# Two squared-relu layers: the norm's row factor moved to the residual addition as its square, and the second tile's transposes moved inside the first tile's pass

**Profiler page.** The page is one execution under the profiler, slowest core; times in us unless marked ns, Lnnn a source line. Parts: engine busy times, 40 slices in busy tenths (PEclk is TensorE's granted clock), DMA queues, the critical chain, the costliest instruction groups (busy, mean ns, idle before and its releaser), DMA issues.

```text
span 907.5 us, 14202 instructions
## 1 busy us (share of the span) xinstructions
PE 877.6 (97%) x5833; PEld 798.3 (88%) x5833; DVE 534.6 (59%) x579; ACT 437.5 (48%) x581; POOL 40.0 (4%) x104
## 2 busy tenths in 40 slices
PE   4999999999999899999999999999999999999997
PEld 4987899999999799888999999989798899999996
DVE  4656555445445579577755555566865665555553
ACT  5366353443435477644644444445465454444441
POOL 3000000000000200311000000010000000000000
PEclk9999999999999899999999999999999999999999
DMA  9721256465455564246665555636301565555511
GB/s 314 290 94 59 81 174 200 164 197 195 164 193 177 194 222 146 93 131 180 204 215 185 185 187 185 186 120 219 110 1 47 186 226 191 186 185 185 185 46 46
DMA packets 99145, 148.59 MB, mean 164 GB/s; under 512 B 3986, under 2 KB 81362, under 8 KB 99106
## 3 DMA queue, kind: packets, MB, share of 16 engines
q1 hardware_dynamic: 97810, 143.50, 48.0%
q0 software_dynamic: 1264, 4.52, 1.6%
q10 hardware_dynamic: 32, 0.02, 0.0%
HBM read 146.97 MB, written 1.05 MB: 163 GB/s over the span
## 4 chain that ended last, share of the span: by engine, by line
PE 91%; DVE 4%; ACT 2%; POOL 1%; DMA 1%; issue 1%; DVEq 0%; POOLq 0%; ACTq 0%
PE bank L1501 27%; PE bank L1502 27%; PE bank L1503 27%; PE bank L2008 1%; PE bank L1985 1%; PE bank L1572 1%; DMA gain<-in_norm_mix 1%; ACT x_norm L571 1%; PE bank L1998 1%; PE bank L1975 1%; PE bank L1657 1%; PE bank L1669 1%; PE bank L1656 1%; DVE x_norm L977 1%; DVE w_lo L957 0%
## 5 line engine op out<-in xcount | busy, mean ns | idle before, releaser
L957 DVE TENSOR_TENSOR w_lo<-w_raw,w_hi 128x2048 fp32r<-128x2048 f32 (+1 forms) x134 | 302.3, 2263 | 151.0 <-ACT w_hi L543 151.0
L543 ACT ACTIVATE w_hi<-w_raw 128x2048 fp32r<-128x2048 f32 (+1 forms) x134 | 252.1, 1888 | 102.5 <-PE bank L1503 93.6
L1501 PE MATMUL bank<-xT_hi,w_hi 128*128 128x256 f32 (+1 forms) x1016 | 288.3, 284 | 0.0
L1503 PE MATMUL bank<-xT_hi,w_lo 128*128 128x256 f32 (+1 forms) x1016 | 287.4, 283 | 0.0
L1502 PE MATMUL bank<-xT_lo,w_hi 128*128 128x256 f32 (+1 forms) x1016 | 287.4, 283 | 0.0
L1501 PEld LDWEIGHTS bank<-xT_hi,w_hi 128*128 128x128 f32 (+1 forms) x1016 | 194.0, 191 | 3.9 <-issue 2.2
L1502 PEld LDWEIGHTS bank<-xT_lo,w_hi 128*128 128x128 f32 (+1 forms) x1016 | 194.1, 191 | 1.6
L1503 PEld LDWEIGHTS bank<-xT_hi,w_lo 128*128 128x128 f32 (+1 forms) x1016 | 194.0, 191 | 0.2
L1501 PE MATMUL bank<-w_hi,ff_hi 128*128 128x512 f32 x344 | 134.4, 391 | 0.0
L1502 PE MATMUL bank<-w_lo,ff_hi 128*128 128x512 f32 x344 | 134.3, 390 | 0.0
L1503 PE MATMUL bank<-w_hi,ff_lo 128*128 128x512 f32 x344 | 133.8, 389 | 0.0
(11 more groups left out here) (213 smaller groups left out, 698.1 us busy)
## 6 DMA issues: line engine op xcount, KB each, us to landing
w_raw<-in_ffn_w SPq DMA_DIRECT2D x64, 1024.0 KB, 5.3
w_raw<-in_ffn_w_gate_up SPq DMA_DIRECT2D x22, 1024.0 KB, 5.1
w_raw<-in_ab_w_in SPq DMA_DIRECT2D x12, 1024.0 KB, 5.3
w_raw<-in_ffn_w_down SPq DMA_DIRECT2D x11, 1024.0 KB, 4.9
w_raw<-in_swa_w_in SPq DMA_DIRECT2D x5, 1024.0 KB, 10.8
w_raw<-in_swa_w_out SPq DMA_DIRECT2D x4, 1024.0 KB, 8.1
w_raw<-in_ab_w_out SPq DMA_DIRECT2D x4, 1024.0 KB, 6.4
w_raw<-in_c_w_out SPq DMA_DIRECT2D x4, 1024.0 KB, 5.1
```

The lines of the kernel that those rows point to most:

```text
L543: act.activation(view(w_hi, ch), view(w_raw, ch), ACT.Copy).then_inc(S["hi_done"], 1)
L957: dve.tensor_tensor(view(w_lo, ch), view(w_raw, ch), view(w_hi, ch).bitcast(F32), ALU.subtract).then_inc(S["lo_done"], 1)
L1501: pe.matmul(out, sh, mh, start=first, stop=False)
L1503: return pe.matmul(out, sl, mh, start=False, stop=last)
```

**Starting point.**

- time, median of 3 runs: 909.53 us (908.79 to 910.07)
- the profiled execution: 909.24 us, span 907.5 us
- busy: PE, DVE, ACT, POOL: 877.6 us (97%), 534.6 (59%), 437.5 (48%), 40.0 (4%)
- granted TensorE clock, mean: 0.995 of full speed
- chain that ended last: PE 91%, DVE 4%, ACT 2%, POOL 1%, DMA 1%, issue 1%
- high split of a chunk on ACT (L543), mean of one: 1888 ns
- low split of a chunk on DVE (L957), mean of one: 2263 ns
- half a tile's squares on ACT (L571), mean of one: 627 ns, and 187 ns to read the sum
- PE idle on entering ffn2a: 0.4 us before the second tile's transposes, 0.7 us before its first matmul
- PE idle on entering ffn2b: 0.4 us and 0.8 us at the same two places

**Task.**

```python
def rms_norm_2(x, g):
    xf = x.astype(jnp.float32)
    y = xf * lax.rsqrt(jnp.mean(xf * xf, axis=-1, keepdims=True) + EPS)
    return (y * g.astype(jnp.float32)).astype(x.dtype)

# D_MODEL = 1024, D_FF_2 = 4096
def second_block(x, ...):
    for layer in range(DEPTH_2):          # two layers
        if layer % 2 == 0:
            x = x + ab_mixer(rms_norm_2(x, ab_norm[j]), ...)
        else:
            x = x + mla_mixer(rms_norm_2(x, c_norm[j]), ...)
        hf = rms_norm_2(x, ffn_norm[layer])
        x = x + jnp.square(jax.nn.relu(hf @ ffn_w1[layer])) @ ffn_w2[layer]
    return rms_norm_2(x, final_norm)
```

**Change tried.** In the two squared-relu phases the hidden layer is now fed with the residual times the gain, without the row factor r (`gained`). Since relu(r h)^2 = r^2 relu(h)^2 for r > 0, the factor enters as r^2 (`rsq`, a reciprocal on DVE) where the phase's output is added to the residual. The sums of squares for it are taken by ACT after the first hidden block, into a scratch area (`squares`), and GpSimd makes no factor for norms 4 and 6. PE's transposes of the second tile, which stood after tile 0's pass over the first chunk, stand inside it, ahead of its k = 5 (first half) and k = 7 (second half).

The changed parts of the DVE, ACT and PE programs:

```diff
@@ ACT
+                    aside = squares[:, t, HALF_D[j]] if n in DEFERRED else x_norm[:, t, HALF_D[j]]
+                    act.activation(aside, x_res[:, t, HALF_D[j]], ACT.Square, scale=DM ** -0.5,
                                    accum_out=ssq[:, t, j:j + 1]).then_inc(S["ssq_ready"], 1)
...
+            def enter_deferred(use, n, then):
+
+                for t in range(NT):
+                    transposed_high(use, t)
                 high_upto(then)
...
                 first_hidden_high("ff2_t", f + 1, "ff2_hi")
+                for t in range(NT):
+                    sum_squares((4, 6)[f], t)
                 high_upto(c[4].index + 1)
                 relu_square(f, c[1], 1, 1)
...
-            enter(3, 4, 0, c[2].index + 1)
+            enter_deferred(3, 4, c[2].index + 1)
             squared_relu(0, 2)
...
@@ GpSimd
-            norm((4, 0), (4, 1))
...
-            norm((6, 0), (6, 1))
             norm((7, 0), (7, 1))
@@ DVE
+                    if n - 1 in DEFERRED:
+                        ins = dve.scalar_tensor_tensor(out=x_res[:, t, d], in0=bank[4 + 2 * t + j][:], scalar=rsq[:, t:t + 1],
+                                                       in1=x_res[:, t, d], op0=ALU.mult, op1=ALU.add)
+                    else:
+                        ins = dve.tensor_tensor(x_res[:, t, d], x_res[:, t, d], bank[4 + 2 * t + j][:], ALU.add)
+                    ins.then_inc(S["resid_ready"], 1)
...
+            def gained(n, t, j):
+
+                d = HALF_D[j]
+                dve.wait_ge(S["gain_loaded"], 16 * (n + 1))
+                dve.wait_ge(S["resid_ready"], 4 * additions[n] + 2 * t + j + 1)
+                dve.tensor_tensor(x_norm[:, t, d], x_res[:, t, d], gain[:, n % 2, d], ALU.mult).then_inc(S["xn_ready"], 1)
+
+            def enter_deferred(use, n, then):
+
+                for j in range(2):
+                    add_residual(n, 0, (j,))
+                    gained(n, 0, j)
+                transposed_low(use, 0, (0,))
+                add_residual(n, 1, (0,))
+                gained(n, 1, 0)
+                transposed_low(use, 0, (1,))
+                add_residual(n, 1, (1,))
+                gained(n, 1, 1)
+                transposed_low(use, 1)
+                low_upto(then)
+
+            def squared_factor(n):
+
+                for t in range(NT):
+                    dve.wait_ge(S["ssq_ready"], half_turn(n, t, 1))
+                    step(dve.tensor_scalar(var[:, t:t + 1], ssq[:, t, 0:1], ssq[:, t, 1:2], EPS, ALU.add, ALU.add))
+                step(dve.reciprocal(rsq[:], var[:]))
...
                 low_upto(c[5].index + 1)
+                squared_factor((4, 6)[f])
                 if f == 0:
                     rope_angles()
@@ PE
+                        for kk, action in at:
+                            if k == kk:
+                                action()
                         last = product(dst[t], xT_hi[:, t, k0 + k, :], xT_lo[:, t, k0 + k, :], hi[:, k, :], lo[:, k, :],
                                        k == 0, k == kts - 1)
...
-                visits[0](0, low_count=4 * use + 1)
-                transpose_tile(1, n)
+                if n in DEFERRED:
+                    visits[0](0, low_count=4 * use + 1, at=((5, lambda: transpose_tile(1, n, (0,))), (7, lambda: transpose_tile(1, n, (1,)))))
+                else:
+                    visits[0](0, low_count=4 * use + 1)
+                    transpose_tile(1, n)
```

More of the change, by code:

```diff
@@ L168, in build @@
         rstd = sb("rstd", [P, NT])
+        var = sb("var", [P, NT])
+        rsq = sb("rsq", [P, NT])
         minus_half = sb("minus_half", [P, 16])
@@ L197, in build @@
         ff_h = take(P, 2, SEQ)
+        squares = take(P, NT, DM)
         used[0] = 0
@@ L298, in build @@
         turn = {nt: i + 1 for i, nt in enumerate(norm_order)}
+        DEFERRED = (4, 6)
+        rstd_turn = {nt: i + 1 for i, nt in enumerate(nt for nt in norm_order if nt[0] not in DEFERRED)}
         SWA_PT_BANK = ((2, 2, 2), (2, 2, 2), (2, 2, 2), (2, 0, 1))
@@ L570, in sum_squares @@
                         act.wait_ge(S["ssq_ready"], half_turn(n, t, 0) - 1)
-                    act.activation(x_norm[:, t, HALF_D[j]], x_res[:, t, HALF_D[j]], ACT.Square, scale=DM ** -0.5,
+                    aside = squares[:, t, HALF_D[j]] if n in DEFERRED else x_norm[:, t, HALF_D[j]]
+                    act.activation(aside, x_res[:, t, HALF_D[j]], ACT.Square, scale=DM ** -0.5,
                                    accum_out=ssq[:, t, j:j + 1]).then_inc(S["ssq_ready"], 1)
@@ L589, in enter @@
                 transposed_high(use, 1)
+                high_upto(then)
+            def enter_deferred(use, n, then):
+                for t in range(NT):
+                    transposed_high(use, t)
                 high_upto(then)
@@ L937, in _ @@
             c = sched["ffn2b"]
-            enter(6, 6, 0, c[2].index + 1)
+            enter_deferred(6, 6, c[2].index + 1)
             squared_relu(1, 0)
@@ L974, in normalise @@
                 dve.wait_ge(S["gain_loaded"], 16 * (n + 1))
-                dve.wait_ge(S["rstd_ready"], turn[n, t])
+                dve.wait_ge(S["rstd_ready"], rstd_turn[n, t])
                 for d in HALF_D:
@@ L995, in add_residual @@
                         dve.wait_ge(S["acc_done"], 3 * additions[n] + 2 * t + j + 1)
-                    dve.tensor_tensor(x_res[:, t, d], x_res[:, t, d], bank[4 + 2 * t + j][:],
-                                      ALU.add).then_inc(S["resid_ready"], 1)
+                    if n - 1 in DEFERRED:
[4 more added lines that the diff above has]
+                    ins.then_inc(S["resid_ready"], 1)
             def enter(use, n, early, then):
@@ L1327, in _ @@
             low_upto(o[1].index + 1 + SLOTS)
-            enter(3, 4, 0, sched["ffn2a"][2].index + 1)
+            enter_deferred(3, 4, sched["ffn2a"][2].index + 1)
             def hidden2(f, i, buf, it=0):
@@ L1489, in _ @@
             low_upto(c[1].index + 1 + SLOTS)
-            enter(6, 6, 0, sched["ffn2b"][2].index + 1)
+            enter_deferred(6, 6, sched["ffn2b"][2].index + 1)
             squared_relu(1, 0)
@@ L1520, in feature_major, with token_major @@
                 last.then_inc(S["mm_done"], 1)
-            def token_major(ch, dst, kts=KT, k0=0, ts=(0, 1), tile0=None, low_count=None):
+            def token_major(ch, dst, kts=KT, k0=0, ts=(0, 1), tile0=None, low_count=None, at=()):
                 hi, lo = view(w_hi, ch), view(w_lo, ch)
@@ L1563, in operand_out, with transpose_tile @@
                 accumulate(ch, lambda t, k: xT_hi[:, t, 2 * i + k, :], lambda t, k: xT_lo[:, t, 2 * i + k, :], **more)
-            def transpose_tile(t, n=None):
-                for half in range(2):
+            def transpose_tile(t, n=None, halves=(0, 1)):
+                for half in halves:
                     if n is not None:
@@ L1612, in by_tile, with visit @@
             def by_tile(ch, dst, **more):
-                def visit(t, low_count=None):
+                def visit(t, low_count=None, at=()):
                     if t == 0 and ch.index == 0:
@@ L1617, in visit @@
                         arrived(ch)
-                    token_major(ch, dst, ts=(t,), low_count=low_count, **more)
+                    token_major(ch, dst, ts=(t,), low_count=low_count, at=at, **more)
                 return visit
```

**Effect.** The kernel needs nearly the same time, 0.36% less.

The changed kernel takes 906.02 us (median, 905.73 to 906.36) where the kernel before takes 909.67 (908.75 to 910.07); the ratio is 0.9964, 95% interval 0.9954 to 0.9974. The prediction was 906.5 us. The profiled execution took 906.36 us with a span of 904.4, against 909.24 and 907.5.

What follows compares the result with a forecast made beforehand. The prediction took TensorE, busy for 97% of the span, to bound the kernel. Saving 1.6 us less perhaps 0.1 us in each of two phases, about 3.0 us, takes 909.5 to 906.5 us; range 905.2 to 908.2.

Steps and rivals of the forecast that it cites:

- The step behind the pass: TensorE's hand-over from tile 0 to tile 1: 2.7 us falls to 1.1 us of transposes, saving 1.6 us per phase.
- The gained halves: Tile 1's halves from DVE, first squared-relu phase: there at about 422.3 and 424.3 us, ahead of k = 5 and k = 7.
- A further loss of perhaps 0.1 us in each phase: In each of the two squared-relu phases: perhaps 0.1 us to be taken off the 1.6 us saved.
- At the entries TensorE stops only around the second tile: Entries to the squared-relu phases: TensorE, busy for 97% of the span, stops nowhere else there.
- eight transposes among running matmuls: TensorE at tile 0, first phase: they cost about 1.1 us, from 418.88 to 419.95.
- The squares, moved ahead of two weight splits: ScalarE, ahead of the next two chunks' splits: 2.7 us of work, some 0.7 us of slack left, nothing waits.
- the case against: Moved squares hold up the splits, 2.7 us come back in each phase, near 912 us; chance of slower 0.05.
- The scaled addition: Residual addition with the factor, ending each squared-relu phase: costs about what the plain one does.
- The sum of 3.0 us: Whole kernel: 1.6 us less perhaps 0.1 us saved in each of two phases, about 3.0 us.

**Why the prediction was right, and where a term of it was off.**

The main cause of the gain is that the change takes a chain of work of four engines off TensorE's entry into the second tile, in both squared-relu phases. In the kernel before, tile 0's last matmul starts at 424.37 us and tile 1's first at 427.10: between them TensorE waits for the normalised half, transposes it, and waits for the high and low split. The normalised half comes late since three engines stand in front of it, one after the other, each waiting for the one before. The timeline of the kernel before, second tile, first phase (ScalarE squares the last half, GpSimd makes the factor in two operations, VectorE normalises the two halves):

```profile
422.34 0.63 ACT L571 ACTIVATE x_norm<-x_res 128x512 f32<-128x512 f32 x1 [1.02 <-DVE x_res L996]
...
423.16 0.30 POOL L443 TENSOR_SCALAR mean_sq<-ssq 128x1 f32<-128x1 f32 x1 [5.20 <-ACT x_norm L571]
423.55 0.57 POOL L444 TENSOR_TENSOR rstd<-mean_sq,minus_half 128x1 f32<-128x1 f32 x1
...
424.22 1.41 DVE L977 SCALAR_TENSOR_TENSOR x_norm<-x_res,rstd,gain 128x512 f32<-128x512 f32 x2 [1.32 <-POOL rstd L444]
```

In the changed kernel the two starts are 424.99 and 425.17. From tile 0's first transpose to tile 1's first matmul the two phases fell from 8.22 and 7.94 us to 6.47 and 6.48, together 3.21 us, and the time fell from 909.67 to 906.02 us (ratio 0.9964, interval 0.9954 to 0.9974).

Neither part does this alone. With the factor moved but the transposes behind the pass the kernel took 909.00 us (ratio 0.9995, interval 0.9986 to 1.0004): TensorE no longer waits for the normalised half, but still for the split, 2.01 us from the first transpose to the next matmul. With the transposes inside the pass but the factor as before it took 909.71 us (1.0002, 0.9993 to 1.0011): TensorE waits 1.45 us ahead of k = 5, inside the pass, and the stretch from tile 0's first transpose to tile 1's first matmul stays at 8.23 and 7.95 us. The early operand is what lets the early transposes run without a stop, and the early transposes are what hides the split.

Point by point:

- *The step behind the pass, 2.7 us, falls to the transposes' own cost of 1.1 us, so 1.6 us in each phase.* The gain is right, and the 1.1 us in it partly by luck: it was read from a row that holds 0.28 us of waiting (below). Measured were two groups of four transposes at 0.44 us each, and 0.16 us for the change of tile, which the prediction did not count: 1.04 us together. In the kernel before, the step from tile 0's last matmul to tile 1's first was 2.73 us and the one behind it 0.10 us longer than a plain step of 0.12 us, so 2.73 + 0.10 - 0.12 = 2.71 us went there, and the gain is 1.67 us.
- *The gained halves are there at about 422.3 and 424.3 us.* Right: they were done at 422.04 and 424.04, and their transposes started at 423.16 and 424.32 with no wait.
- *A further loss of perhaps 0.1 us in each phase.* This was too small: it was 0.20 at one place alone. DVE now applies the gain to a half of tile 1 ahead of the low part of tile 0's second half, and TensorE's step in front of k = 4 grew from 0.23 to 0.43 us. The kernel with the factor alone shows the same (0.44), so this belongs to the factor's part and not to the place of the transposes. The trace puts it down to DVE's order: the low part starts at 421.96, right behind the gain, and is done at 422.64, 0.25 us after TensorE could have used it.
- *At the entries TensorE stops only around the second tile, and eight transposes among running matmuls cost 1.07 to 1.1 us.* This was the mis-sized term. In the first phase TensorE stopped at the first tile too. Its first transpose starts at 418.88 and the next matmul at 419.95, 1.07 us later, but the normalised half that the last four need was done only at 419.48 (418.06 + 1.42). In the second phase it was done at 715.91, in time, and the same eight took 0.79 us (715.77 to 716.56):

```profile
418.06 1.42 DVE L977 SCALAR_TENSOR_TENSOR x_norm<-x_res,rstd,gain 128x512 f32<-128x512 f32 x2 [1.94 <-POOL rstd L444]
...
714.49 1.42 DVE L977 SCALAR_TENSOR_TENSOR x_norm<-x_res,rstd,gain 128x512 f32<-128x512 f32 x2 [1.92 <-POOL rstd L444]
...
715.77 1.03 PE L1572 MATMUL bank<-ident,x_norm 128*128 128x128 f32 x8
716.56 0.48 PE L1501 MATMUL bank<-w_hi,xT_hi 128*128 128x512 f32 x1
```

In the changed kernel they take 0.79 us in both phases. The prediction took a row with 0.28 us of waiting in it for a pure cost, and so missed that the change also shortens the first phase there. That is nearly all of the difference between 1.75 us in the first phase and 1.46 in the second.
- *The squares, moved ahead of two weight splits, cost nothing, since 0.7 us of slack is left; the case against was that they hold up the splits and 2.7 us come back in each phase, near 912 us.* Right, also in its size: in the changed kernel the first chunk behind the squares is ready about 0.8 us before TensorE takes it. With the squares over 32 of 512 columns, 1.6 us less work on ACT, the stretch from tile 0's first transpose to the end was 485.75 us against 485.70. With the squares done twice, 2.45 us more work, TensorE waited 1.73 us in the phase, so 0.72 us was absorbed, and the kernel took 910.45 us, slower than the one before (ratio 1.0011, interval 1.0001 to 1.0020).
- *The scaled addition costs about what the plain one does.* Off by a little: 750 ns against 685. The rest of the two phases, from tile 1's first matmul on, grew by 0.12 and 0.11 us, which fits two such additions on the path at each phase's end. In the first phase this rest is 174.02 or 174.03 us in the changed kernel, with the factor alone and with the squares over 32 columns, and 173.90 or 173.92 in the kernel before and with the transposes inside alone. So it comes with the factor's part, and neither with the length of the squares nor with the place of the transposes; whether it is the addition was not tried apart.

The sum of 3.0 us came out so close by some luck, since the misses are small and of opposite sign. Put together from the traces it is 2 x 1.67 + 0.28 - 2 x 0.20 - 0.23 = 3.0 us: 0.14 us more at the step behind the pass and 0.28 us at the first tile were gained unforeseen, and the waits at k = 4 and the rest of the phases took 0.43 us more than the 0.2 us allowed for. The span of the profiled execution fell by 3.1 us. The medians differ by 3.65; the interval of the ratio reaches from 2.4 to 4.2 us, and the profiled executions differ by over 1 us before either phase begins, so nothing more is read into the other 0.5 us.

The Trainium skill, "Perfetto Trace Analysis", section "Optimization Strategy", says to find the gaps on the engine that bounds the kernel, see what blocks it there and make those dependencies start sooner or finish faster. By that rule the trace agrees for the whole change, 3.21 us at the two entries; the runs with one part each add that the dependency that starts sooner gave little (0.81 us from the first transpose to the end) as long as the wait behind it stayed, and that the instructions moved to an earlier place gave nothing while their operand was late.

**What to carry to other kernels.**

A wait of the bounding engine that is made of two links, an operand that comes late and a result that is long to make, may have to be loosened at both, as here; build each part alone before judging either, since their gains need not add (here 0.8 and 0.0 us apart, 2.9 together). When work is moved off a chain, look for the next thing it stands in front of, and compare the slack there with its length: here 2.7 us of squares left 0.7 us, and 2.45 us more of them cost 1.7 us in each phase. Before a row is taken as the cost of an operation, look at the same operation elsewhere in the trace, where its operands were early: the shorter one is the cost.

**What the runs showed of the hardware.**

- In the changed kernel DVE starts an operation of 128x512 behind another 0.61 us after it (415.53 to 416.14), but 0.78 us after it where it waits for a semaphore that the one in front raises (414.75 to 415.53, the addition and the gain of the same half). The gain raises a semaphore too, and the addition behind it, which does not wait for it, still starts after 0.61 us. So what costs 0.17 us is the wait. The Trainium skill, "VectorE: DVE Perf Modes", section "The DRAIN you can't avoid", has eight chained copies take as long with a semaphore after each as with one after the last, and says that "the semaphore costs nothing extra here". For an operation that waits for the semaphore of the one in front this trace does not agree, and the measurement decides.

```profile
414.75 0.68 DVE L1012 TENSOR_TENSOR x_res<-x_res,bank 128x512 f32<-128x512 f32 x1
...
415.53 0.69 DVE L1033 TENSOR_TENSOR x_norm<-x_res,gain 128x512 f32<-128x512 f32 x1
416.14 0.68 DVE L1012 TENSOR_TENSOR x_res<-x_res,bank 128x512 f32<-128x512 f32 x1
```

- An operation with a scalar and two tensors of 128x512 takes DVE 750 ns, one with two tensors 682 to 693 ns, whether one of the two tensors lies in PSUM or not.
- Four 128x128 transposes between matmuls of 256 columns cost TensorE 0.44 us, 0.36 to the next matmul and 0.08 behind it. Eight in a row, between matmuls of 512 columns, cost 0.87 us: 0.79 to the next matmul, and 0.08 behind it (419.49 to 419.80, where a plain step is 0.23). So two groups of four cost no more than one of eight.
